# Weights stored by partition on the host, and one transfer for a gate/up chunk

## The edit

On the host, ada_w, w_in and gate/up are stored so that what one partition receives from one transfer lies together: 32 KB of float32 for each of the first two ada_w blocks, 16 KB for a later ada_w or a w_in block, 8 KB for a chunk of gate and up. Before, the pieces were 4 KB (first two ada_w), 2 KB (later ada_w, w_in) and 512 B (gate, up). The two transfers of a gate/up chunk become one. The bytes and the order of the loads are the same.

```diff
@@ -171,18 +171,17 @@
 
     x_d = din("x", [S, D])
     c_d = din("c_l", [128, 8])
-    adaw_d = din("ada_w", [D, 6 * D])
+    adaw_d = din("ada_w_l", [128, 12, 8, 512])
     adabT_d = din("ada_bT", [128, 48])
     adabg_d = din("ada_bg", [2, D])
-    win_d = din("w_in", [D, NIN])
+    win_d = din("w_in_l", [128, 7, 8, 512])
     convw_d = din("convw_l", [128, 12])
     wout_d = din("w_out", [D, D])
     ln1g_d = din("ln1_g", [1, D])
     ln1b_d = din("ln1_b", [1, D])
     ln1gT_d = din("ln1_gT", [128, 8])
     ln1bT_d = din("ln1_bT", [128, 8])
-    wg_d = din("w_gate", [D, DFF])
-    wu_d = din("w_up", [D, DFF])
+    wgu_d = din("w_gu_l", [NFC, 128, 2, 8, 128])
     wd_d = din("w_down", [DFF, D])
     ln2g_d = din("ln2_g", [1, D])
     ln2b_d = din("ln2_b", [1, D])
@@ -192,11 +191,6 @@
     dec_d = din("dec", [128, 12])
     rope_d = din("rope", [NB, 128, 768])
     out_d = nc.dram_tensor("out", [S, D], F32, kind="ExternalOutput").ap()
-
-    adaw_v = adaw_d.rearrange("(kc p) n -> p kc n", p=128)
-    win_v = win_d.rearrange("(kc p) n -> p kc n", p=128)
-    wg_v = wg_d.rearrange("(kc p) n -> p kc n", p=128)
-    wu_v = wu_d.rearrange("(kc p) n -> p kc n", p=128)
 
     A = Arena(nc, 207 * 1024)
 
@@ -279,7 +273,7 @@
 
     wgu += [A.alloc([2, 8, 128], BF16, at=X0 + 4096 * i) for i in range(3)]
 
-    adab = [A.alloc([8, 1024], BF16, at=at) for at in (Y0 + 8192, Y0 - 16384)]
+    adab = [A.alloc([2, 8, 512], BF16, at=at) for at in (Y0 + 8192, Y0 - 16384)]
     adal = [A.alloc([8, 512], BF16, at=at) for at in (G0, Y0 - 8192)]
 
     Cs4 = [A.alloc([512], F32, at=Y0 - 16384 + 2048 * i) for i in range(3)] + [Cs]
@@ -338,7 +332,7 @@
             return li % NW if li < len(LOADS) - 3 else NW + li - (len(LOADS) - 3)
 
         def wcount(li):
-            return 32 * (li // NW + 1 if li < len(LOADS) - 3 else 1)
+            return 16 * (li // NW + 1 if li < len(LOADS) - 3 else 1)
 
         def pair(p):
             return 4 if AUX[p] % 2 == 0 else 6
@@ -391,7 +385,7 @@
             for i, blk in enumerate(ADA_FIRST):
                 e.wait_ge(d_ada[2 + i], 16)
                 for half in range(2):
-                    mod_columns(adab[i][:, :, half * 512:(half + 1) * 512], 0, VEC_COL[2 * blk + half])
+                    mod_columns(adab[i][:, half, :, :], 0, VEC_COL[2 * blk + half])
             e.wait_ge(s["dve_mod"], 2)
             x_group(7, 0)
             e.wait_ge(s["act_h"], 4)
@@ -1139,12 +1133,12 @@
         @block.gpsimd
         def _(e):
             def ada_load(w, sem, blk):
-                e.dma_start(out=w, in_=adaw_v[:, :, blk * 512:(blk + 1) * 512]).then_inc(sem, 16)
+                e.dma_start(out=w, in_=adaw_d[:, blk, :, :]).then_inc(sem, 16)
 
             for i, blk in enumerate(ADA_FIRST):
-                e.dma_start(out=adab[i], in_=adaw_v[:, :, blk * 1024:(blk + 1) * 1024]).then_inc(d_ada[2 + i], 16)
+                e.dma_start(out=adab[i], in_=adaw_d[:, 2 * blk:2 * blk + 2, :, :]).then_inc(d_ada[2 + i], 16)
             for j in range(7):
-                e.dma_start(out=win[:, j, :, :], in_=win_v[:, :, j * 512:(j + 1) * 512]).then_inc(d_win[j], 16)
+                e.dma_start(out=win[:, j, :, :], in_=win_d[:, j, :, :]).then_inc(d_win[j], 16)
             e.memset(mone, -1.0)
             e.memset(eps1, LN_EPS)
             e.memset(mhalf, -0.5).then_inc(s["pl_c"], 1)
@@ -1181,8 +1175,7 @@
                     e.wait_ge(s["pe_gu"], 2 * (load_last[i - NW] + 1))
                 if w >= NW:
                     e.wait_ge(s["pe_gu"], 2 * a_done[2, 1, 3])
-                e.dma_start(out=wgu[w][:, 0, :, :], in_=wg_v[:, :, fc * 128:(fc + 1) * 128]).then_inc(d_wgu[w], 16)
-                e.dma_start(out=wgu[w][:, 1, :, :], in_=wu_v[:, :, fc * 128:(fc + 1) * 128]).then_inc(d_wgu[w], 16)
+                e.dma_start(out=wgu[w], in_=wgu_d[fc, :, :, :, :]).then_inc(d_wgu[w], 16)
 
             def head_rstd(n):
                 e.wait_ge(s["dve_mv"], n + 1)
@@ -1384,13 +1377,14 @@
     cst = _constants(S)
     f = lambda a: np.ascontiguousarray(np.asarray(a, dtype=np.float32))
     shared = dict(
-        ada_w=f(ada_w[0]), ada_bT=f(np.asarray(ada_b[0]).reshape(48, 128).T),
+        ada_w_l=f(np.asarray(ada_w[0]).reshape(8, 128, 12, 512).transpose(1, 2, 0, 3)), ada_bT=f(np.asarray(ada_b[0]).reshape(48, 128).T),
         ada_bg=f(np.stack([np.asarray(ada_b[0])[2048:3072], np.asarray(ada_b[0])[5120:6144]], axis=0)),
-        w_in=f(w_in[0]),
+        w_in_l=f(np.asarray(w_in[0]).reshape(8, 128, 7, 512).transpose(1, 2, 0, 3)),
         convw_l=f(np.asarray(conv_w[0]).reshape(3, 4, 128).transpose(2, 1, 0).reshape(128, 12)),
         w_out=f(w_out[0]), ln1_g=f(ln1_g[0]).reshape(1, -1), ln1_b=f(ln1_b[0]).reshape(1, -1),
         ln1_gT=f(np.asarray(ln1_g[0]).reshape(8, 128).T), ln1_bT=f(np.asarray(ln1_b[0]).reshape(8, 128).T),
-        w_gate=f(w_gate[0]), w_up=f(w_up[0]), w_down=f(w_down[0]),
+        w_gu_l=f(np.stack([np.asarray(w_gate[0]), np.asarray(w_up[0])]).reshape(2, 8, 128, NFC, 128).transpose(3, 2, 0, 1, 4)),
+        w_down=f(w_down[0]),
         ln2_g=f(ln2_g[0]).reshape(1, -1), ln2_b=f(ln2_b[0]).reshape(1, -1), **cst)
     in_maps = []
     for b in range(B):
```

## The computation

```python
def reference(x, c, ada_w, ada_b, w_in, conv_w, w_out, ln1_g, ln1_b,
              w_gate, w_up, w_down, ln2_g, ln2_b):
    sc = jax.nn.silu(c)
    mod = sc @ ada_w[layer] + ada_b[layer]          # ada_w: 1024 x 6144
    shift_m, scale_m, gate_m, shift_f, scale_f, gate_f = [...]
    h = x * (1.0 + scale_m) + shift_m
    mix = _hybrid_mixer(h, w_in[layer], conv_w[layer], w_out[layer])   # w_in: 1024 x 3584
    x = _layernorm(DN_ALPHA * x + gate_m * mix, ln1_g[layer], ln1_b[layer])
    h = x * (1.0 + scale_f) + shift_f
    ff = _swiglu(h, w_gate[layer], w_up[layer], w_down[layer])         # w_gate, w_up: 1024 x 2816
    x = _layernorm(DN_ALPHA * x + gate_f * ff, ln2_g[layer], ln2_b[layer])
    return x

def _swiglu(h, w_gate, w_up, w_down):
    return (jax.nn.silu(h @ w_gate) * (h @ w_up)) @ w_down
```

## Baseline

| | before |
|---|---|
| time, median of 3 runs | 862.01 us (859.28 to 862.45) |
| profiled execution | 859.0 us, span 857.5 us (slowest core) |
| PE busy | 785.1 us, 92% of the span |
| DVE / POOL / ACT busy | 439.6 / 325.3 / 222.5 us |
| DMA packets | 108959, of which 79712 under 512 B |
| GpSimd's queue (q0) | 94640 packets, 39.33 MB, 42.1% of 16 engines |
| SyncE's queue (q1) | 14256 packets, 45.83 MB, 16.7% of 16 engines |
| w_gate, issue to landing | 37 loads of 256 KB, median 6.1 us |
| w_in, issue to landing | 7 loads of 1024 KB, median 64.8 us |

### Profiler output for the unedited kernel

How to read it: one execution, slowest core, us unless ns; L and a number is a source line. 1 busy time by engine, 2 the same in 40 slices (tenths; PEclk the granted TensorE clock), 3 DMA queues, 4 the chain that set the end, 5 groups by cost and what they waited for, 6 DMA issues and landing times.

```text
span 857.5 us, 13007 instructions; the slowest of 8 cores (854.9 to 857.5 us)
## 1 busy us (share of the span) xinstructions
PE 785.1 (92%) x4360; PEld 395.5 (46%) x4360; DVE 439.6 (51%) x746; ACT 222.5 (26%) x391; POOL 325.3 (38%) x333
## 2 busy tenths in 40 slices
PE   0378999998999988999999999999999999999983
PEld 0334445555454544444554444444444444444661
DVE  0037454755687755457468854311224422277856
ACT  1021344435433544522531100011110011122320
POOL 4002235763654653312245500122320035476734
PEclk9689999999999999999999999999999999999997
DMA  9999988670102391249979940257462039965212
GB/s 180 176 161 206 209 189 175 121 135 15 68 26 75 103 144 50 74 77 102 119 89 146 151 58 1 43 81 98 57 92 24 1 44 148 104 94 104 99 75 98
DMA packets 108959, 85.98 MB, mean 100 GB/s; under 512 B 79712, under 2 KB 95328, under 8 KB 108896
## 3 DMA queue, kind: packets, MB, share of 16 engines
q0 software_dynamic: 94640, 39.33, 42.1%
q1 hardware_dynamic: 14256, 45.83, 16.7%
HBM read 116.08 MB, written 8.39 MB: 145 GB/s over the span
## 4 chain that ended last, share of the span: by engine, by line
PE 83%; DVE 5%; DMA 5%; issue 3%; POOL 2%; ACT 1%; DVEq 0%; another core or an unknown queue 0%; POOLq 0%; ACTq 0%
PE ps L605 35%; PE ps L632 18%; PE ps L364 9%; PE ps L373 7%; DMA arena<-w_in 5%; PE ps L443 5%; PE ps L381 3%; PE ps L450 1%; PE ps L358 1%; DVE arena L985 1%; PE ps L495 1%; DVE arena L913 1%; DVE arena L928 1%; DVE arena L870 0%; DVE arena L863 0%
## 5 line engine op out<-in xcount | busy, mean ns | idle before, releaser
L605 PE MATMUL ps<-arena 128*128 128x512 bf16 (+1 forms) x1520 | 308.9, 364 | 2.5 <-DVE arena L1037 2.5
L605 PEld LDWEIGHTS ps<-arena 128*128 128x128 bf16 x1520 | 148.3, 98 | 158.6 <-issue 3.0
L632 PE MATMUL ps<-arena 128*128 128x512 bf16 x704 | 156.2, 382 | 2.9 <-DVE arena L1037 2.9
L1037 DVE TENSOR_TENSOR arena<-ps,arena 128x512 bf16<-128x512 f32 (+1 forms) x95 | 61.1, 648 | 162.4 <-PE ps L605 147.7
L789 ACT ACTIVATE arena<-ps 128x512 f32<-128x512 f32 (+1 forms) x95 | 53.4, 564 | 321.4 <-PE ps L605 321.3
L632 PEld LDWEIGHTS ps<-arena 128*128 128x128 bf16 x704 | 69.1, 98 | 86.1 <-issue 5.5
L364 PE MATMUL ps<-arena 128*128 128x512 bf16 x384 | 90.0, 384 | 8.5 <-DMA arena<-w_in 4.4
L1249 POOL TENSOR_TENSOR arena<-arena 128x1024 bf16<-128x1024 f32 x22 | 52.0, 2365 | 99.3 <-PE ps L632 99.2
L1184 POOL DMA_DIRECT2D arena<-w_gate x37 | 34.5, 931 | 142.0 <-PE ps L605 136.3
L373 PE MATMUL ps<-arena 128*128 128x512 bf16 x384 | 88.0, 383 | 0.0
L1083 DVE TENSOR_TENSOR arena<-ps,arena 128x512 f32<-128x512 f32 x64 | 43.8, 690 | 46.4 <-PE ps L632 46.4
(11 more groups left out here) (89 smaller groups left out, 795.8 us busy)
## 6 DMA issues: line engine op xcount, KB each, us to landing
arena<-x SPq DMA_DIRECT2D x32, 512.0 KB, 5.3
arena<-w_down SPq DMA_DIRECT2D x22, 512.0 KB, 5.8
arena<-w_gate POOLq DMA_DIRECT2D x37, 256.0 KB, 6.1
arena<-w_up POOLq DMA_DIRECT2D x37, 256.0 KB, 7.7
arena<-ada_w POOLq DMA_DIRECT2D x8, 1024.0 KB, 10.8
arena<-w_in POOLq DMA_DIRECT2D x7, 1024.0 KB, 64.8
out<-arena SPq DMA_DIRECT2D x14, 512.0 KB, 2.7
arena<-ada_w POOLq DMA_DIRECT2D x2, 2048.0 KB, 30.8
```

What stands on the lines that cost most here:

```text
L605: ins = e.matmul(ps[pb + gu][:, 0:ncol], lhsT=wgu[w][:, gu, kc, :], rhs=h2T[b][:, kc, cs], start=(kc == 0), stop=(kc == 7))
L632: ins = e.matmul(ps[pb + half], lhsT=aT[:, tb, fi, t * 128:(t + 1) * 128], rhs=wd_s[:, fi, half * 512:(half + 1) * 512], start=(fi == 0), ...
L1037: e.tensor_tensor(out=aT[:, b, fi, cs], in0=ps[2 * (k % 2) + 1][:, 0:ncol], in1=sgate[k % 4][:, 0:ncol], op=ALU.mult).then_inc(s["dve_a"], 1)
```

## On the chip

New time over old: 1.030, so slower.

| | before | after |
|---|---|---|
| time, median | 860.71 us (859.28 to 862.45, 4 runs) | 886.99 us (882.87 to 889.65, 4 runs) |
| span of the slowest core in the profiled execution | 857.5 us | 881.3 us |
| PE busy | 785.1 us | 787.6 us |
| DMA packets | 108959 | 22095 |
| GpSimd's queue (q0), share of 16 engines | 42.1% | 28.8% |

The ratio is 1.030, 95% interval 1.026 to 1.0341: slower by some 26 us (the time before has one run more here than in the table further up). Some executions had one half of the chip at a lower granted clock and took longer; they are left out of every time here, so the experiments further down are set against 860.72 us, the median of 12 executions of the kernel before. PE does the same work in nearly the same busy time; it starts later.

The account below looks back on a forecast made before the run. PE work bounds the kernel after a start-up bound by bytes. x near 43 to 46 us plus 10.5 us puts the first projection 6 to 9 us late; likeliest plus 6: 868 us, 8 times in 10 between 856 and 874.

Parts of the forecast that it names:

- The rate does not rise with longer rows: Start-up weight loads: the start looks bound by bytes; 0 to 10% from the layout, at most 4 us at 47.91.
- x is starved: First x block: queues alternate packet by packet, so x lands near 43 to 46 us instead of 19.68.
- The rival: Start-up loads: long rows cut into few-KB packets, ada_w and w_in 5 to 10% earlier, 858.5 us; chance of faster 0.28.
- The first projection 6 to 9 us late: After the first x block: 10.5 us of work follow x, so the first projection starts near 54 to 57 us.
- Having w_in at hand already gives back a little: First projection: w_in already loaded recovers a little of the 6 to 9 us delay; no size given.
- likeliest is plus 6: Whole kernel: the late first projection, less a little given back, most likely adds 6 us, giving 868 us.
- the sum: Start-up: x near 43 to 46 us plus 10.5 us, first projection 6 to 9 us late, likeliest plus 6.
- The gate/up part gives nothing: Later gate/up loads: they can become much cheaper and give nothing, as PE there has almost no DMA wait.

## Review

### Why the prediction was right in its mechanism and wrong in its size

The forecast was 868 us, and 886.99 us were measured. The main cause of the 26 us is that long weight rows starve the loads of x. The DMA engines take turns between GpSimd's queue (the weights) and SyncE's queue (x and tables) one packet at a time, and a packet is one whole contiguous row. In the changed kernel 101 weight packets of 16 KB written went beside 100 x packets of 4 KB from 6 to 18 us; x got 0.41 MB in this time where it had 1.55 MB. With the rows of ada_w and w_in cut to 2 KB again, and everything else of the change kept, the kernel took 862.03 us against 860.72. With the old weight loads and x rows of 512 B instead of 4 KB it took 890.98 us. The Trainium skill ("DMA: Bandwidth & Descriptors", section "Queues, rings and completion order") says that an engine goes round-robin over its queues at packet granularity, and speaks of packets of several descriptors. The traces agree on the turns. On the unit they point to a single row, of any length from 512 B to 32 KB: from 7 to 50 us of the changed kernel each queue started 557 packets on the 16 engines, and their running counts were never more than 8 apart, which drains of nine or more rows at a time would hardly give.

- **The rate does not rise with longer rows (forecast: by 0 to 10%): right, at its low end.** From 6 to 18 us the start read 308 GB/s before and 309 GB/s after, with rows of 4 KB and of 32 KB. Neither kernel was held by its row length there. The Trainium skill (the same page, section "Bandwidth") gives about 358 GB/s of HBM for a core when both cores of a stack stream; the 308 and 309 lie below it.
- **x is starved (forecast: it lands near 43 to 46 us): right, but 5 to 8 us short.** It ended PE's wait at 51.19 us. The forecast let the 32 x packets of an engine meet 16 of ada_w and only some 11 of w_in, and gave no reason for the 11. Taken one for one, 32 x packets meet 16 of ada_w and 16 of w_in: 2.1 + 8.4 + 4.2 MB at 0.31 MB/us is 47 us, and with the 3.4 us at which the x transfer begins in the chain of waits, 51 us, an estimate. The rival, that long rows are cut into packets of a few KB and x keeps its share, did not come: each of the 101 packets held a whole row.
- **The first projection 6 to 9 us late: mis-sized.** It was 15.2 us late (63.06 against 47.91). x came 5 to 8 us later than forecast, and the chain behind it took 11.9 us (51.19 to 63.06) and not 10.5: the making of h (the scaled and shifted x that the projections read) was counted only until PE began to wait.
- **"Having w_in at hand already gives back a little": wrong.** The first four w_in blocks took PE from 63.06 to about 93.4 us, 30.4 us, and from 47.91 to 77.99, 30.1 us, before. PE had waited only 0.72 us between these blocks, so there was little to give back, and the first three blocks took 23.47 us instead of 22.46: the granted clock was 0.62 of full speed in their first 7 us and had been 0.77.
- **The step that failed is "likeliest is plus 6": the sum ended with the first x block.** It took over from the kernel before that behind the start there is almost no wait for a load; the second x block broke that. In the profiled executions the projection behind it came 24.8 us late: 15.2 us from the first block, where the sum had 6 to 9, and 9.6 us behind it, where the sum had nothing. The second x block is loaded while the last four w_in blocks are still queued, and what its queue holds takes the same kind of turns. The late second block made PE wait 7.05 us more in the changed kernel, and its transposes took 2.65 us longer after that idle time, at a granted clock of 0.57 where they had 1.00: 9.7 us that the sum did not have. With only the w_in rows long, PE waited 16.37 us for the second x block and the kernel took 877.78 us, 17.1 more than before; with only the ada_w rows long, x landed 21 us late and the kernel took 865.93 us, 5.2 more, because until 40 us PE would have waited for ada_w anyway. Alone, then, the w_in rows cost much more than those of ada_w, and the two do not simply add up (17.1 and 5.2 against 26). With both long, the first x block met long rows to its end and came at 51.19 us, not at 40.77, and the second came at 100.48 us, not at the 96.49 of long w_in rows alone. The small tables had been held back too and stood ahead of it, 319 packets with 0.04 MB from 60 to 75 us, so that its first row began at 88.4 us though it was issued at 60.58; that this makes the 4 us is read from the trace, and no run tests it alone.
- **The gate/up part gives nothing: right.** Its issue on GpSimd fell from 67.2 us (34.5 for w_gate, 32.7 for w_up) to 21.6 us in all and the share of GpSimd's queue from 42.1% to 28.8%; PE never waited for gate/up, and the kernel with that part kept and the rows of ada_w and w_in short stood at 1.0015 (0.9999 to 1.0031) of the time before.

### What to carry to other kernels

When two DMA queues were busy at once in these runs, what counted for a load was its number of packets times the packet length of the other queue. So before a row is made longer, look for loads on other queues that the critical path needs in the same stretch: they can be delayed though nobody touched them. Longer rows brought no higher rate here (308 GB/s with 4 KB, 309 with 32 KB), and cheaper loads off the critical path paid nothing. Follow a delay through every later use of the same queue: here the second block of x added 9.6 us to the 15.2 us of the first.

### What was not expected of the hardware

- The turns are one for one over a factor of 8 in the bytes read of a packet: 101 to 100 with 32 KB against 4 KB, and 741 to 733 with 4 KB against 512 B the other way round.
- The starved queue held up its issuer: the issue of the tables ident_b and rope took 6.26 and 12.49 us of SyncE's time in the kernel after, 0.53 and 0.66 us before, and 0.62 and 0.73 us with the rows cut short again.
- Loads of small tables waited their turns like any other: the load of rope took 79.6 us from issue to landing after, 25.0 us before, with the same 384 KB.
